# All DRAM conversions of the weights to bf16 issued in the first stage, directly behind the stage's own weight load

## What was changed

The eight conversions, of which four stood in the second block, one in the third and three at the head of the last, are all issued by GpSimd in the first block, right behind the load of `Wu`. Sources, destinations and semaphores are the same, and so are the places where SyncE waits for them, all in the last block.

```diff
@@ first block, pool @@
             e.dma_start(out=Wu, in_=w_in_part(W_U, [128, 8, 512])).then_inc(wu_in.sem, 16)
+            for src, d0 in ((wps_l, 0), (g1_l, 512), (wpa_l, 1536), (g2_l, 2048)):
+                e.dma_start(out=wm_d[:, :, d0:d0 + (512 if src is wps_l or src is wpa_l else 1024)], in_=src).then_inc(conv_mg.sem, 16)
+            e.dma_start(out=wo_d, in_=wo_l).then_inc(conv_wo.sem, 16)
+            for src, dst, s in ((wg_l, wgu_d[:, :, 0:2048], conv_gu), (wu_l, wgu_d[:, :, 2048:4096], conv_gu), (wd_l, wd_d, conv_wd)):
+                e.dma_start(out=dst, in_=src).then_inc(s.sem, 16)
             e.iota(IOKI, pattern=[[1, 128]], base=0, channel_multiplier=0).then_inc(io_done.sem, io_done.up("iotak"))
@@ second block, pool @@
             e.memset(M00, 0.0).then_inc(z_ok.sem, z_ok.up("m00"))
-            for src, d0 in ((wps_l, 0), (g1_l, 512), (wpa_l, 1536), (g2_l, 2048)):
-                e.dma_start(out=wm_d[:, :, d0:d0 + (512 if src is wps_l or src is wpa_l else 1024)], in_=src).then_inc(conv_mg.sem, 16)
             e.wait_ge(sc.sem, sc.at(("back", 1)))
@@ third block, pool @@
             e.dma_start(out=Wkv, in_=w_in_part(W_KV, [128, 8, 452])).then_inc(wkv_in.sem, 16)
-            e.dma_start(out=wo_d, in_=wo_l).then_inc(conv_wo.sem, 16)
@@ last block, pool @@
-            for src, dst, s in ((wg_l, wgu_d[:, :, 0:2048], conv_gu), (wu_l, wgu_d[:, :, 2048:4096], conv_gu), (wd_l, wd_d, conv_wd)):
-                e.dma_start(out=dst, in_=src).then_inc(s.sem, 16)
```

## The computation

```python
h = rms(x, norm1_g)
u, q, k, v, qi, ki, wi, g_ssm, g_att = split(h @ w_in)    # 512, 512, 64, 64, 256, 64, 4, 1024, 1024
y_ssm = s5_scan(u)                    # 32 groups x 64 complex states, gelu, then a gate by w_glu
q, k, ki = rms(q), rms(k), rms(ki)
score = sum_h relu(qi_h . ki) * wi_h  # indexer, causal; the 256 best keys of each query are kept
y_att = softmax(q . k over the kept keys / 8) v           # 8 heads of 64, one key/value head
x = x + (sigmoid(g_ssm) * (y_ssm @ w_proj_ssm) + sigmoid(g_att) * (y_att @ w_proj_attn)) @ w_out
h2 = rms(x, norm2_g)
x = x + (silu(h2 @ w_ffn_gate) * (h2 @ w_ffn_up)) @ w_ffn_down    # d_ff = 2816
```

## Where the time went without the edit

| | before |
|---|---|
| median of 3 runs | 1736.89 us (1731.77 to 1820.49) |
| the profiled execution | 1729.07 us |
| its span, slowest core | 1727.5 us |
| spans of the eight cores | 1698.1 to 1727.5 us |
| PE / DVE / ACT / POOL busy | 69% / 56% / 46% / 14% |
| the conversions' queue (q0), packets and bytes | 7856, 29.24 MB |
| share of the 16 DMA engines taken by q0 | 13.4% |

### Its profile

How to read it: one execution, slowest core, us unless ns; L and a number is a source line. 1 busy time by engine, 2 the same in 40 slices (tenths; PEclk the granted TensorE clock), 3 DMA queues, 4 the chain that set the end, 5 groups by cost and what they waited for, 6 DMA issues and landing times.

```text
span 1727.5 us, 22821 instructions; the slowest of 8 cores (1698.1 to 1727.5 us)
## 1 busy us (share of the span) xinstructions
PE 1191.1 (69%) x6390; PEld 512.3 (30%) x6390; DVE 971.6 (56%) x1498; ACT 795.7 (46%) x1174; POOL 240.8 (14%) x1035
## 2 busy tenths in 40 slices
PE   2334317577721028879888779888688789898898
PEld 1111303013300003334333334333233334443443
DVE  4876464124620456778778778977877762123211
ACT  5222203013430356686577677677868834202210
POOL 0000100000020332323133212312312100000000
PEclk9666655558955557999999989999889989999899
DMA  5112990319399992314325323323413222385331
GB/s 147 36 61 57 95 118 37 61 17 220 81 148 161 125 139 74 140 57 149 116 97 172 103 90 103 123 74 113 144 56 114 77 74 98 110 287 212 111 110 50
DMA packets 82268, 188.07 MB, mean 109 GB/s; under 512 B 39136, under 2 KB 51680, under 8 KB 72416
## 3 DMA queue, kind: packets, MB, share of 16 engines
q1 hardware_dynamic: 69680, 156.32, 29.4%
q0 software_dynamic: 7856, 29.24, 13.4%
q10 hardware_dynamic: 4608, 1.05, 0.4%
HBM read 193.21 MB, written 47.71 MB: 139 GB/s over the span
## 4 chain that ended last, share of the span: by engine, by line
PE 33%; issue 11%; DVE 9%; ACT 8%; POOL 4%; another core or an unknown queue 4%; DMA 2%; POOLq 0%; DVEq 0%; ACTq 0%; SPq 0%
PE psall L1367 12%; PE psall L1336 7%; PE psall L1381 6%; DVE arena L1525 3%; PE psall L1302 3%; ACT arena L1415 3%; ACT arena L1432 2%; PE psall L1299 2%; PE psall L1314 2%; PE psall L1347 1%; DMA arena<-q_scratch 1%; DVE arena L1542 1%; ACT arena L1403 1%; POOL arena L1646 1%
## 5 line engine op out<-in xcount | busy, mean ns | idle before, releaser
L1525 DVE TENSOR_SCALAR_CACHE_REDUCE arena<-arena 128x640 uint8<-128x640 f32 (+6 forms) x224 | 314.0, 1407 | 110.5 <-POOL arena L1647 103.8
L1415 ACT ACTIVATE arena<-arena 128x768 uint8<-128x768 f32 (+6 forms) x224 | 303.9, 1357 | 109.2 <-POOL arena L1647 98.4
L1367 PE MATMUL psall<-arena 128*128 128x512 bf16 x1408 | 321.3, 384 | 3.9 <-ACT arena L1468 3.1
L1336 PE MATMUL psall<-arena 128*128 128x512 bf16 x768 | 185.6, 400 | 55.7 <-DMA arena<-wm_scratch 46.9
L1367 PEld LDWEIGHTS psall<-arena 128*128 128x128 bf16 x1408 | 137.0, 99 | 172.4 <-issue 16.1
L1432 ACT ACTIVATE arena<-psall 128x1024 bf16<-128x1024 f32 x136 | 138.5, 1019 | 102.4 <-PE psall L1302 99.6
L1381 PE MATMUL psall<-arena 128*128 128x512 bf16 x704 | 165.5, 390 | 5.7 <-DMA arena<-wd_scratch 3.8
L1336 PEld LDWEIGHTS psall<-arena 128*128 128x128 bf16 x768 | 76.8, 102 | 157.3 <-issue 79.1
L1645 POOL TENSOR_SCALAR arena<-arena 128x2 int32<-128x2 f32 x210 | 48.0, 229 | 532.5 <-DVE arena L1525 385.6
L1299 PE MATMUL psall<-arena 64*128 64x512 bf16 x272 | 58.7, 426 | 76.2 <-DVE arena L1544 53.1
L1603 DVE TENSOR_TENSOR arena<-arena,psall 128x512 bf16<-128x512 f32 x88 | 59.9, 686 | 89.0 <-PE psall L1367 84.2
(11 more groups left out here) (236 smaller groups left out, 1535.0 us busy)
## 6 DMA issues: line engine op xcount, KB each, us to landing
arena<-wgu_scratch SPq DMA_DIRECT2D x44, 1024.0 KB, 4.8
arena<-wm_scratch SPq DMA_DIRECT2D x32, 768.0 KB, 6.0
arena<-x SPq DMA_DIRECT2D x32, 512.0 KB, 4.9
arena<-wd_scratch SPq DMA_DIRECT2D x16, 1024.0 KB, 5.2
arena<-wo_scratch SPq DMA_DIRECT2D x8, 1024.0 KB, 5.1
y<-arena SPq DMA_DIRECT2D x32, 256.0 KB, 2.0
arena<-wd_scratch SPq DMA_DIRECT2D x8, 768.0 KB, 7.3
wgu_scratch<-w_ffn_gate POOLq DMA_DIRECT2D x1, 5632.0 KB, 74.0
```

The costliest lines, as they stand in the source:

```text
L1336: i = e.matmul(bank(st), lhsT=w[:, o0 + 128 * kc:o0 + 128 * kc + 128], rhs=src[:, kc, :], start=(kc == 0), stop=(kc == n - 1))
L1367: i = e.matmul(bank(st), lhsT=w[:, kc, :], rhs=XB[:, kc, :], start=(kc == 0), stop=(kc == 7))
L1415: e.activation(out=jk[:, 0:width(qt)], in_=isc[qt], func=AF.Sign, bias=bias, accum_out=CNT[:, k, 1:2]).then_inc(ca.sem, ca.up((k, j)))
L1525: e.tensor_scalar(out=jk[:, 0:width(qt)], in0=isc[qt], scalar1=thr, scalar2=float(KSEL - width(PAIR[k][1])), op0=ALU.is_ge, op1=ALU.add, a ...
```

## On the chip

Slower: a run takes 1.8% more time than it did.

The changed kernel took 1765.86 us (median, 1760.55 to 1769.42), beside 1739.05 us for the kernel before in the same runs: ratio 1.0178, 95% interval 1.0148 to 1.0207, about 31 us slower. The interval reaches over 1.02, so it is slower clear of noise, but by under or over 2% isn't settled. The profiled executions have spans of 1761.7 us (core 1, slowest) and 1727.5 us (core 0), 34.2 us apart. The granted PE clocks of all cores lie at 0.81 to 0.82 of full speed in both, so the clock is no part of the difference.

A forecast was written before the change was run, and what follows sets the result against it. The prediction took shared, nearly full DMA engines to bound the first stage and the head of the last. Its sum was 1737 - 77 (last stage) + 15 (x and start) + 75 (transpose) = 1750 us, range 1695 to 1805.

The forecast's parts named there:

- the chance of within 2%: Whole kernel: chance 0.48 of a time within 2% of the kernel before; faster by over 2% 0.17, slower 0.35.
- 90 forecast: First two stages: 15 us lost for x loads and the start, plus 75 us for u's transpose through DRAM.
- two ways I gave for the transpose of u through DRAM: First stage: sixteen reads take 84 us, 65 more, or wait for the conversions' end, net 80 us; 75 taken.
- the second: First stage: transpose reads get almost no share until near 300 us, 113 us late; eight later loads return 33: 80 us.
- The 15 us I added for x and the start: First stage: x loads have slack, so they and the start were given 15 us of loss.
- The end near 300: First stage: 25 MB take about 260 us, beside 40 us for x and small loads, reaching about 300 to 335 us.
- the argument that x has slack: First stage: x loads can be delayed, since their queue waits 95.5 us for DVE; 15 us given with the start.
- 77 us back in the last stage: Head of last stage: without three feed-forward conversions, first pair's search ends at about 552 us, not 629.5; gain kept.
- 8 for the first tile and 32 rounds of 2 us: Head of last stage: first pair's search needs some 8 us for the first tile, then 32 rounds of 2 us.

## Review

### Why the prediction was wrong in its size

**The main cause: the first stage had room for half of the conversions.** The DMA engines were free for 119 of its 188 us; the conversions are 228 us of engine work. The stage grew by 117 us, to 305, with the engines at 95%, and the last three stages gave back 24 + 4 + 55 = 83. With w_ffn_up and w_ffn_down issued in the third stage instead, the first took 211 us; with all three feed-forward conversions put back at the head of the last stage it took 206 us and the kernel was 12 us faster than before. The engines' work is set by the bytes and hardly by the length of the rows: with w_ffn_down's rows cut into sixteen it was 230 us, the first stage took 301 us, and the kernel's ratio to the kernel before was 1.015, beside 1.018. What doesn't fit is a lower bound of the loss, not the loss:

| in the first stage | engine work, us | over the free 119 us | stage grew by, us |
|---|---|---|---|
| five small conversions | 77 | 0 | 18 |
| these and w_ffn_gate | 126 | 7 | 23 |
| the three of the feed-forward alone | 154 | 35 | 87 |
| all eight | 228 | 109 | 117 |

The large remainder, 52 us with the three feed-forward conversions alone, goes by way of x: u reached DRAM 89 us late and passed it as quickly as before. ScalarE waited 95 us for the tiles of x, 30.2 us at a time beside w_ffn_gate and 34.7 beside w_ffn_down, whose packets are 4 and 33 KB, and afterwards, from 200 to 240 us, the engines were left at a share of 0.11.

**The direction: right.** I forecast slower by 13 us (1750, range 1695 to 1805), with the chance of within 2% the largest; it was slower by about 31 (ratio 1.0178, interval 1.0148 to 1.0207), inside the range, but over twice the size.

**What the first two stages lose: 90 forecast, 93 measured, in part by luck.** Of the two ways I gave for the transpose of u through DRAM, it was the second: hardly any share until the conversions end near 300 us (the last ended at 297, 7.6 + 289.1), and then the eight loads of M00 free of them. I had 113 us late there and 33 back, 80 in all; the trace has 117 and 24, which is 93. The 15 us I added for x and the start made up for it, but in this way they don't add: u was 23 us late, and this is inside the 117. On another core the reads of u began 49 us later still, and its first stage ended at the same time (304.4 us, beside 305.0). The end near 300 was itself two errors against each other: 260 us of work for the conversions and 40 for the rest, where the trace has 228 and 63 (18.6% of 305 us, and 6 for Wu). And the argument that x has slack because its queue waits 95.5 us for VectorE failed: ScalarE waited 83.8 us for x in the changed kernel, and with only the five small conversions early the stage lost 18 us with u's way through DRAM as quick as before.

**The step that failed: 77 us back in the last stage; it was 55.** I had the search of the first pair end 77 us into the stage: 8 for the first tile and 32 rounds of 2 us. It ended 101 us into it (666.1 - 564.7), 154 before, so 53 came back, and the rest of the stage kept them. The first count started 16 us into the stage, not 8: PE waited 10.8 us for the first indexer tile, issued behind the load of norm2_g, also with no conversion in flight. And the rounds took 85 us, not 64. From 594 to 612 us they are about 2.0 us apart. Then VectorE and ScalarE compute the next tiles' scores in between and rounds are up to 5 us apart; and from 641 us on GpSimd serves two searches in turn. In order of time, the changed kernel's GpSimd, first operation of a round:

```profile
608.34 0.21 POOL L1644 TENSOR_SCALAR arena<-arena 128x2 int32<-128x2 f32 x1 [0.79 <-ACT arena L1417]
610.35 0.21 POOL L1644 TENSOR_SCALAR arena<-arena 128x2 int32<-128x2 f32 x1 [0.79 <-ACT arena L1417]
612.37 0.21 POOL L1644 TENSOR_SCALAR arena<-arena 128x2 int32<-128x2 f32 x1 [0.79 <-ACT arena L1417]
615.33 0.21 POOL L1644 TENSOR_SCALAR arena<-arena 128x2 int32<-128x2 f32 x1 [1.57 <-DVE arena L1527]
620.32 0.46 POOL L1644 TENSOR_SCALAR arena<-arena 128x2 int32<-128x2 f32 x1 [3.02 <-DVE arena L1527]
623.09 0.21 POOL L1644 TENSOR_SCALAR arena<-arena 128x2 int32<-128x2 f32 x1 [0.78 <-ACT arena L1417]
```

That part of the time belongs to the search and was there before, too (two rounds of the kernel before are 583.6 - 578.4 = 5.2 us apart); I had counted it as due to the conversions. The last stage took 1204, 1199 and 1197 us in the three other kernels with the feed-forward conversions out of it, and 1254 us in the one with them in it, so 49 to 55 us is the worth of that move wherever they go; by the medians of the eight cores it is 45 to 48.

**The sum again.** With the terms as measured, 55 for 77, 93 for 90, and 4 back in the third stage, which I had put at nothing: 1737 - 55 - 4 + 93 = 1771 us, 34 us over the kernel before, as the profiled executions are (1761.7 and 1727.5). The ratio gives 31. The 22 us of the last stage alone turn the forecast of 13 us into 35.

**What stays open.** Whether the eight conversions in another order, or fewer at a time behind the x loads, would lose less was not tried; nor was one that spreads them over all four stages by their room.

### What to carry to other kernels

Background transfers are free only up to the engine time that a stage leaves free: multiply its length by one minus its DMA share, and compare with the share times span of what is to be moved in. What doesn't fit is the least that the stage will grow by, and it can grow by much more when loads that its arithmetic waits for share the engines (35 us over the room cost 87). Then ask which of the stage's own transfers are on its path, since they advance one packet for each of the neighbour's, and a neighbour with long rows holds them back longest. When a stall at the head of a stage is to be removed, price what remains of it without the stall from rounds that already run beside other work, not from the fastest ones.

### What the runs showed of the hardware

- With two queues at work, the engines take their packets in turn, whatever their size: 119 and 119, 59 and 58, 1361 and 1361, 1009 and 1010 packets, all 16 engines together, in stretches of 12 to 40 us. A packet of the conversions was 1.5 KB (2.00 MB / 1361) to 33 KB (2.10 MB / 64); one of u 256 bytes. A packet isn't always a row: the queue's count rose by 3920 when w_ffn_down went in 4096 short rows, so its 256 long rows had been 176 packets. The Trainium skill, "DMA: Bandwidth & Descriptors", section "Queues, rings and completion order", has each engine go round the queue rows and switch at packet boundaries; the trace agrees, with those counts beside it.
- So a queue of short rows can get almost nothing while the engines look full: 0.7% of their time and 0.01 MB in 15 us, beside 102.5% for the conversions.
- The issue itself is held: in the changed kernel a single issue of a 128 KB read of u took 58.8 us on SyncE's queue, 1.7 us at most before. What stands behind it waits: with two conversions in the third stage single issues of spills took 46.0 and 47.1 us, and the 32 spills of q and of the indexer's queries went out only from 514 us.
- One conversion's time from issue to landing says little of its cost: w_ffn_down's was 174.8 us before, 289.1 in the changed kernel, and 127.2 in the third stage, where it ran with w_ffn_up alone ahead. All conversions with the weight loads of that queue took 13.4% of 1727.5 us, 231 us of the 16 engines, before, and 14.0% of 1761.7 us, 247 us, after.
